# Hybrid attention and gated FFN step on eight cores: another pacing of group B's attention beside two projections, and the evictions of kA1, vA1 and the turned outputs moved to VectorE

**Profiler page.** How to read it: one execution, slowest core, us unless ns; L and a number is a source line. 1 busy time by engine, 2 the same in 40 slices (tenths; PEclk the granted TensorE clock), 3 DMA queues, 4 the chain that set the end, 5 groups by cost and what they waited for, 6 DMA issues and landing times.

```text
span 3152.2 us, 41098 instructions; the slowest of 8 cores (3139.2 to 3152.2 us)
## 1 busy us (share of the span) xinstructions
PE 2904.6 (92%) x15468; PEld 1389.0 (44%) x15468; DVE 1269.2 (40%) x1920; ACT 1008.5 (32%) x1739; POOL 289.7 (9%) x317
## 2 busy tenths in 40 slices
PE   3859888889999999999998998889999999999997
PEld 2325445444444444444444444444444444444443
DVE  2126711455540443442444355345540343443445
ACT  3036777344322220220225155244322220220223
POOL 0013500000100001001000000000000001001001
PEclk9879999999999999999999999989999999999998
DMA  9989545694949749858757995394947737747659
GB/s 200 154 125 152 87 76 81 98 184 147 111 60 116 90 57 108 84 67 117 91 70 171 159 156 91 77 168 135 128 53 93 93 52 90 81 60 93 72 70 121
DMA packets 362712, 333.71 MB, mean 106 GB/s; under 512 B 43478, under 2 KB 343302, under 8 KB 354582
## 3 DMA queue, kind: packets, MB, share of 16 engines
q0 software_dynamic: 331536, 263.48, 65.0%
q1 hardware_dynamic: 30982, 67.60, 6.9%
HBM read 533.68 MB, written 44.07 MB: 183 GB/s over the span
## 4 chain that ended last, share of the span: by engine, by line
PE 80%; DMA 7%; ACT 4%; DVE 3%; issue 3%; POOL 1%; SPq 1%; another core or an unknown queue 1%; DVEq 0%; ACTq 0%; POOLq 0%
PE PS L1221 38%; PE PS L1235 17%; PE PS L1195 7%; PE PS L1048 7%; PE PS L1045 4%; DMA M<-w_mod 3%; ACT M L1420 1%; PE PS L957 1%; DMA M<-xs 1%; PE PS L1157 1%; DMA M<-w_in 1%; DMA M<-xp 1%; PE PS L1175 1%; SPq L2022 1%; DMA M<-w_up 1%
## 5 line engine op out<-in xcount | busy, mean ns | idle before, releaser
L1221 PE MATMUL PS<-M 128*128 128x512 bf16 x5632 | 1221.8, 380 | 10.6 <-ACT M L1447 5.8
L1221 PEld LDWEIGHTS PS<-M 128*128 128x128 bf16 x5632 | 551.5, 98 | 678.8 <-issue 18.6
L1235 PE MATMUL PS<-M 128*128 128x512 bf16 x2816 | 613.6, 380 | 0.0
L1823 DVE SCALAR_TENSOR_TENSOR M<-PS,taps,M 128x1023 f32<-128x1023 f32 (+1 forms) x176 | 225.4, 1281 | 771.3 <-ACT M L1458 771.3
L1458 ACT ACTIVATE M<-PS,taps 128x1024 f32<-128x1024 f32 x176 | 211.7, 1204 | 938.5 <-PE PS L1221 938.5
L1235 PEld LDWEIGHTS PS<-M 128*128 128x128 bf16 x2816 | 275.7, 98 | 332.9 <-issue 5.7
L1048 PE MATMUL PS<-M 128*128 128x512 bf16 x1536 | 360.3, 384 | 10.1 <-DMA M<-w_in 9.3
L1826 DVE SCALAR_TENSOR_TENSOR M<-PS,taps,M 128x1023 f32<-128x1023 f32 (+1 forms) x176 | 225.5, 1281 | 18.4
L1195 PE MATMUL PS<-M 128*128 128x512 bf16 x1024 | 226.8, 383 | 1.6 <-ACT M L1409 0.8
L1048 PEld LDWEIGHTS PS<-M 128*128 128x128 bf16 x1536 | 147.5, 99 | 170.1 <-issue 21.7
L1843 DVE TENSOR_TENSOR M<-PS,M 128x512 f32<-128x512 f32 x192 | 126.8, 686 | 234.2 <-PE PS L1235 234.2
(11 more groups left out here) (185 smaller groups left out, 2069.7 us busy)
## 6 DMA issues: line engine op xcount, KB each, us to landing
M<-w_up POOLq DMA_DIRECT2D x80, 1024.0 KB, 18.3
M<-w_mod POOLq DMA_DIRECT2D x24, 2048.0 KB, 28.9
M<-w_down POOLq DMA_DIRECT2D x32, 1408.0 KB, 13.1
M<-w_in POOLq DMA_DIRECT2D x18, 2048.0 KB, 22.6
M<-xs SPq DMA_DIRECT2D x16, 1024.0 KB, 13.9
M<-w_out POOLq DMA_DIRECT2D x8, 2048.0 KB, 24.3
M<-xp SPq DMA_DIRECT2D x16, 1024.0 KB, 9.7
ys<-M SPq DMA_DIRECT2D x8, 1024.0 KB, 5.7
```

The source lines that it names most:

```text
L1221: m = e.matmul(out=bank(pb + tb), lhsT=W[:, c, hf * 256 + ci * 128:hf * 256 + (ci + 1) * 128], rhs=hT[:, c, tb * 512:(tb + 1) * 512], star ...
L1235: m = e.matmul(out=bank(b), lhsT=gT[:, k, t * 128:(t + 1) * 128], rhs=W[:, k, :], start=k == 0, stop=k == 10)
L1823: e.scalar_tensor_tensor(out=a3[:, :, 1:ln], in0=p3[:, :, 0:ln - 1], scalar=taps[:, 0, ch:ch + 1], in1=a3[:, :, 1:ln], op0=ALU.mult, op1=A ...
```

**Old kernel.**

| | before |
|---|---|
| time, median of 3 runs | 3218.84 us (3180.76 to 3444.23) |
| the profiled execution: its own time, its span | 3153.77 us, 3152.2 us |
| TensorE busy, share of the span | 2904.6 us, 92% |
| VectorE busy | 1269.2 us, 40% |
| ScalarE busy | 1008.5 us, 32% |
| chain that ended last | PE 80%, DMA 7%, ACT 4%, DVE 3%, issue 3% |

**Reference program.**

```python
# latent path (g = 1 in the kernel); the context path (g = 0) is the same without window, bias, rotary and cache
h = rms_norm(xs, g_attn_pre) * (1 + sc1) + sh1
qa, ka, va, qb, kb, vb = project(h, w_in)            # 8 + 8 + 8 heads of group A, 8 query and 2 key/value heads of group B
oa = neighbourhood_attention(qa, ka, va, cache_a_k, cache_a_v, rpb)
qb = rope_2d(rms_norm(qb, g_qnorm)); kb = rope_2d(rms_norm(kb, g_knorm))
ob = attend(qb, concat(cache_b_k, kb), concat(cache_b_v, vb))     # softmax(q k^T * scale) v, 1280 keys
o = concat(oa, ob) @ w_out
xs = xs + ga1 * rms_norm(o, g_attn_post)
...
xs = xs + ga2 * rms_norm(conv_ffn(...), g_ffn_post)
```

**Change tried.** The totals given for group B's steps go from 106.0 to 74.0 (latent) and from 28.0 to 21.2 (context). The yields of the generators add up to 73.9 and 21.1. Evictions of the latent pieces `kA1` (`turned_out`) and `vA1` (`v_out`) and of the turned outputs (`b_T`) move from ScalarE to VectorE; `a_s` and `a_o` wait for them under their new semaphore. The entries of the functions in the engines' tables are left out here.

```diff
             if not turned:
                 icnt[0] += 1
             ic = icnt[0]
-            out = "q_out" if turned and nm[0] == "q" else "in_out"
+            out = "q_out" if turned or (g, nm) == (1, "vA1") else "in_out"
             u = p.bank((b,), ((out, key),))
             p.add("in_mm", key, b, 0, turned, u)
             p.tick(tbanks[ic % len(tbanks)] if tbanks is not None else dbanks[(dcnt[0] + 1) % len(dbanks)])
...
         if g:
             cgo = cache_A(g, 1, 194, 7)
             p.add("bias_load", 1)
-            sB = Side(attn_B(g, (0, 1), ((2, 3), (4, 5))), 106.0)
+            sB = Side(attn_B(g, (0, 1), ((2, 3), (4, 5))), 74.0)
         else:
-            sB = Side(attn_B(g, (0, 1), ((4, 5), (2, 3))), 28.0)
+            sB = Side(attn_B(g, (0, 1), ((4, 5), (2, 3))), 21.2)
         for k, nm in enumerate(("kA1", "vA1")):
             corun(dense_in(g, nm, (6, 7), None, mods[nm]), 28.5, sB, 1.0 / (2 - k))
             if k == 0 and g:
...
                     q.wait_ge(*to("bmask", 0))
                 elif g == 1:
                     q.wait_ge(*to("q_out", (1, "qA1", 2 * h + s // 4)))
-                    q.wait_ge(*to("in_out", (1, "kA1", 7)))
+                    q.wait_ge(*to("q_out", (1, "kA1", 7)))
                     q.wait_ge(*to("ca_out", 1))
                     q.wait_ge(*to("bmask", 1))
                 else:
...
                     for c in range(2):
                         m = e.matmul(out=out, lhsT=vA[:, 2 + 2 * s + c, h, :], rhs=pt[:, c * 256:(c + 1) * 256], start=c == 0, stop=c == 1)
                 else:
-                    q.wait_ge(*to("in_out", (1, "vA%d" % half, 7)))
+                    q.wait_ge(*to("q_out" if half else "in_out", (1, "vA%d" % half, 7)))
                     q.wait_ge(*to("cv", (half, 1)))
                     out, pt = bank(5)[:, (s % 4) * 128:(s % 4 + 1) * 128], PTA1[i % 2]
                     nnb = nk // 128
...
                 q.wait_ge(*to("cb_ln", 0))
                 e.activation(out=stat(st + 1), in_=stat(st + 2), func=AF.Exp, scale=0.5).then_inc(*by("cb_ex", 0))
 
-            def turned_out(key, b):
-                g, nm, i = key
-                if nm[0] == "k":
-                    q.wait_ge(*to("in_full", key))
-                    e.copy(out=kA[:, i // 2, 256 + (i % 2) * 512:256 + (i % 2 + 1) * 512], in_=bank(b)).then_inc(*by("in_out", key))
-
             def v_out(key, b):
                 g, nm, t = key
+                if nm == "vA1":
+                    return
                 q.wait_ge(*to("in_full", key))
                 q.wait_ge(*to("k_fix", 3))
                 e.copy(out=vA[:, 2 + t, :, :], in_=bank(b).rearrange("p (h d) -> p h d", h=4)).then_inc(*by("in_out", key))
...
                     q.wait_ge(*to("b_pv", (g, i - 4)))
                 e.activation(out=PTB[i % 4], in_=bank(b), func=AF.Exp, bias=negB[:, g:g + 1], scale=1.0).then_inc(*by("b_e", (g, i)))
 
-            def b_T(g, h, s, ob, un):
-                if g == 0:
-                    return
-                q.wait_ge(*to("b_t", (g, un)))
-                e.copy(out=OT[:, 8 + h, s * 512:(s + 1) * 512], in_=bankb(ob)[:, 0:512]).then_inc(*by("ot_B", (g, un)))
-
             def o_out(g, t, j, b, st):
                 q.wait_ge(*to("o_full", (g, t, j)))
                 if t or j:
...
             def turned_out(key, b):
                 g, nm, i = key
                 hh, tb = i // 2, i % 2
-                if nm[0] != "q":
-                    return
                 q.wait_ge(*to("in_full", key))
-                if g == 1:
+                if nm[0] == "k":
+                    e.tensor_copy(out=kA[:, hh, 256 + tb * 512:256 + (tb + 1) * 512], in_=bank(b)).then_inc(*by("q_out", key))
+                elif g == 1:
                     e.tensor_scalar(out=qA[:, hh, tb * 512:(tb + 1) * 512].rearrange("p (r q) -> p r q", q=64),
                                     in0=bank(b).rearrange("p (r q) -> p r q", q=64)[:, :, ::-1], scalar1=SCALE, scalar2=None,
                                     op0=ALU.mult).then_inc(*by("q_out", key))
                 else:
                     e.tensor_scalar(out=qA[:, hh, tb * 512:(tb + 1) * 512], in0=bank(b), scalar1=SCALE, scalar2=None,
                                     op0=ALU.mult).then_inc(*by("q_out", key))
+
+            def v_out(key, b):
+                g, nm, t = key
+                if nm == "vA1":
+                    q.wait_ge(*to("in_full", key))
+                    e.tensor_copy(out=vA[:, 2 + t, :, :], in_=bank(b).rearrange("p (h d) -> p h d", h=4)).then_inc(*by("q_out", key))
 
             def tok_out(key, b, stg, tmp, before, k3):
                 g, nm, t = key
...
                 m.then_inc(*by("b_nrm", (g, un)))
 
             def b_T(g, h, s, ob, un):
-                if g:
-                    return
+                n = 512 if g else 256
                 q.wait_ge(*to("b_t", (g, un)))
-                q.wait_ge(*to("yo%d" % (2 + h // 4), (1, 2 + h // 4, 0)))
-                e.tensor_copy(out=OT[:, 8 + h, s * 256:(s + 1) * 256], in_=bankb(ob)[:, 0:256]).then_inc(*by("ot_B", (g, un)))
+                if g == 0:
+                    q.wait_ge(*to("yo%d" % (2 + h // 4), (1, 2 + h // 4, 0)))
+                e.tensor_copy(out=OT[:, 8 + h, s * n:(s + 1) * n], in_=bankb(ob)[:, 0:n]).then_inc(*by("ot_B", (g, un)))
 
             def o_out(g, t, j, b, st):
                 q.wait_ge(*to("gt", (0, g)))
```

More of the change, by code:

```diff
@@ L1482, in scalar_engine @@
             do = {"setup3": setup3, "n1": n1, "raw": raw, "q1_out": q1_out, "k1_out": k1_out, "modulate": modulate, "fix": fix, "ca": ca, "cb": cb,
-                  "turned_out": turned_out, "v_out": v_out, "tok_out": tok_out, "norm_out": norm_out, "norm_root": norm_root, "heads_T": heads_T,
-                  "a_p": a_p, "a_t": a_t, "a_o": a_o, "b_s": b_s, "b_T": b_T, "o_out": o_out, "o_chain": o_chain, "put_mod": put_mod,
+                  "v_out": v_out, "tok_out": tok_out, "norm_out": norm_out, "norm_root": norm_root, "heads_T": heads_T,
+                  "a_p": a_p, "a_t": a_t, "a_o": a_o, "b_s": b_s, "o_out": o_out, "o_chain": o_chain, "put_mod": put_mod,
                   "conv": conv, "f_out": f_out, "fin_rs": fin_rs}
@@ L1862, in vector_engine @@
                   "k1_out": k1_out, "shift_T": shift_T, "modulate": modulate, "fix_part": fix_part, "fix": fix, "taps": taps_T, "cb": cb,
-                  "bias_mask": bias_mask, "mod_block": mod_block, "mod_cols": mod_cols, "turned_out": turned_out, "tok_out": tok_out,
+                  "bias_mask": bias_mask, "mod_block": mod_block, "mod_cols": mod_cols, "turned_out": turned_out, "v_out": v_out, "tok_out": tok_out,
                   "norm_out": norm_out, "norm_sum": norm_sum, "norm_scale": norm_scale, "rope_sum": rope_sum, "heads_T": heads_T, "a_s": a_s,
```

**Predicted.** TensorE was taken to have nearly enough to do where the change acts. Gains of 10 and 3 us made 13 of 3153.77 us (0.4%); as timed runs lie above the profiled execution, the forecast was 3165 us, between 3128 and 3215.

**After the run.** The edit hardly moved the run time (+0.45%).

| | before | after |
|---|---|---|
| time, median (20 runs each) | 3165.78 us | 3175.87 us |
| ratio to before, 95% interval | | 1.0045 (1.0024 to 1.0067) |
| the profiled execution: its own time, its span | 3153.77 us, 3152.2 us | 3173.76 us, 3172.2 us |
| latent stage on core 7, first half tile of `kA1` to that of `qA1` | 183.3 us (395.2 to 578.5) | 173.6 us (402.1 to 575.7) |
| context stage on core 7, the same marks | 99.7 us (1942.0 to 2041.7) | 121.9 us (1936.6 to 2058.5) |

What follows compares the result with a forecast made beforehand.

Steps and rivals of the forecast that it cites:

- the context term: Context group, 32 steps: fewer steps follow each other directly, an estimated gain of 3 us.
- The latent term: Beside latent kA1 and vA1: shorter bursts remove some 10 us of TensorE's 16.7 us idle before score matmuls.
- The wait for modulation weights: Latent vA1: the 7.0 us wait before a modulation block goes, about 7 us arises behind tile 2; the two cancel.
- Copies queueing on VectorE: Slower end: copies queue behind normalisations and the early block waits its whole 29.5 us landing; together some 15 us added.

**Why the prediction had the wrong direction.**

The change lets TensorE run group B's attention in bursts between the half tiles of a projection (eight matmuls each). A step of that attention is one block of scores, its exponential and the output matmuls; when the outputs of a unit, one head's block of queries, are complete, VectorE normalises them and TensorE turns them by a transpose. The prediction put the time at 3165 us, out of a gain of 13 us: some 10 in the latent stage and 3 in the context stage, the stretches in which each group's attention runs beside the pieces `kA1` and `vA1`. Measured was a loss of 0.45%, some 14 us.

The main cause of the slowdown is one number in the context group. Its new total, 21.2 for 28.0, makes a burst of group B almost exactly one step long and cuts it so that TensorE turns a unit's output right behind the matmuls that make it, with only one block of scores between. The turn then waits for VectorE's normalisation: 31 times and 38.2 us in the context stage instead of 15 times and 18.8 us, and the stage took 121.9 us instead of 99.7. With that number alone in the old kernel the time was 1.0079 of before; with that number put back in the changed kernel it was 0.9974; with the same spread but the bursts cut ahead of the turn, the waits were 2.9 us, the stage 80.3 us and the time 0.9947.

- **The step that failed: the context term, forecast as 3 us gained.** It was argued that in the context group fewer of the 32 steps would follow each other directly. That is true, and it decides nothing: what counts is whether half a projection tile lies between a unit's output matmuls and its turn, and that became rarer (from 17 of 32 units to 1). The term measured 22 us lost in the stage, 19.4 of them in this one wait. It was an estimate without a row, although the trace of before had one: 18.8 us of idle time before the turns, ended by VectorE, in a stage of 99.7 us. That row asks which steps pay and why, and the answer lies in the order of the plan.
- **The latent term, forecast as some 10 us gained, came out near that size, in part by luck.** The latent stage went from 183.3 to 173.6 us on core 7, which gained most; the median over the eight cores fell by 5.7 us, and from the first half tile of `kA1` to the output projection by 6.8 us. With the context number put back the kernel gained 0.26%, some 8 us. But the gain was to come from the waits of scores for ScalarE, and these fell by only 2.2 us (16.1 to 13.9).
- **The wait for modulation weights moved as forecast, but did not cancel out.** The prediction said that the old wait of 7.0 us would go and that a new one of about 7 us would stand before the block behind tile 2 of `vA1`, reached about 22 us after its load is issued. On core 7 TensorE reached it 21.6 us after the issue, and the load was there at 24.3 us, not at the 29.5 us assumed, so the new wait is 2.7 us (4.7 on core 1, 1.4 on core 4). The old wait had also cost clock: behind 7.0 us of idle time TensorE ran at a granted clock of 0.50, its lower level of 1.2 GHz, and the 16 matmuls of the block took 1.90 us, against 1.05 us after. TensorE's busy time in the stage fell by 3.5 us in all (156.8 to 153.3); what gives the rest of that was not taken apart, nor was the share of the new pacing against that of the moved copies.
- **Copies queueing on VectorE, named as the way to a slower end, did not bring it.** The kernel with the copies on VectorE and the old context number took 0.9974 of the time of before, and in the latent stage after the change the projection's matmuls waited 0.0 us.
- **The latent group turns outputs without a half tile between as well** (16 of 16 units, before 10), but waits 2.5 us for it (before 1.4): there the plan puts a turn three steps behind the unit's last matmuls, in the context group one. The same way of pacing was safe in one group and not in the other.
- **The time, 3175.87 us, lay within the forecast range of 3128 to 3215 us** and within 2%, but that range had room for either sign, and the sum had it wrong: 10 + 3 us gained, where about 8 us were gained and 22 lost.

The Trainium skill, Perfetto Trace Analysis, section Optimization Strategy, advises to look for the gaps on the engine that is to be sped up and for the semaphore that ends them. That led to the cause here: TensorE's gaps before the turns, 38.2 us, end with VectorE. The same section of the Trainium skill says that a gap that repeats on the engine that should be saturated can mean too little room in SBUF or PSUM for the next tile. That was not the reason here: of the 31 repeating gaps two were left when the order alone was changed, without any buffer added.

**What to carry to other kernels.**

When two streams are interleaved by a ratio, look at where the ratio cuts the unit of the side stream: a ratio of one unit per slot locks the cut in place, and the place is then paid for nearly every time: the bad one left 31 of 32 units uncovered here, the good one 2. Put the cover (here half a projection tile) between a producer and the consumer that needs a round trip over another engine, and check it in the instruction order of the plan before timing. Price a pacing change in every stage that it touches, by the waits that the stage already shows.

**What the runs showed of the hardware.**

VectorE took 425 ns for the copy of a turned output of 128x512 in bf16 that took ScalarE 579 ns, but 692 ns for a projection tile of 128x512 in f32 for which ScalarE took 587 ns: which engine evicts faster depended on the tile's type. The round trip TensorE, VectorE (a reciprocal and a multiplication), TensorE for 128x256 values cost TensorE 0.73 us of idle time behind one block of scores when nothing stood ahead of it on VectorE, 0.84 us with a copy of turned keys ahead, and 1.57 us with a cast ahead that itself waited for ScalarE. With half a projection tile between, 1.73 us from its first matmul to the next instruction, 30 of 32 units left TensorE no idle time. Behind a wait of 7.0 us the granted clock of TensorE was 0.50 (1.2 GHz), and 16 matmuls took 1.90 us that took 1.05 us behind a wait of 2.7 us.
